# Modulation weights cut by contraction chunks, with the vector tables loaded ahead of the ring

**Profile.** One profiled execution on the slowest core, in us unless ns is written; L12 is line 12 of the kernel. 1 busy time (PEld: TensorE's weight loads), 2 busy tenths in 40 slices (PEclk: granted clock), 3 DMA queues, 4 the chain that ended last, 5 costly groups with the idle time before them and its releaser, 6 DMA issues. The chain is left out here.

```text
span 1721.1 us, 20139 instructions
## 1 busy us (share of the span) xinstructions
PE 1529.2 (89%) x8000; PEld 891.9 (52%) x8000; DVE 565.4 (33%) x1443; ACT 258.1 (15%) x579; POOL 3.8 (0%) x6
## 2 busy tenths in 40 slices
PE   4999999989889989595969999999897997996868
PEld 2756788764444444242438477878553543442424
DVE  2368236353611121111133862452615121111112
ACT  2034122030000000000030432220200000000001
POOL 0000000000000000000000000000000000000000
PEclk8999999999989999798989999999998999998979
DMA  9653622938999999999895346338489999999991
GB/s 373 260 199 137 267 110 87 390 154 341 419 432 409 411 430 432 430 429 432 345 368 214 150 153 251 147 133 361 176 347 420 430 408 423 430 430 431 431 419 75
DMA packets 48710, 545.86 MB, mean 317 GB/s; under 512 B 12704, under 2 KB 13472, under 8 KB 15584
## 3 DMA queue, kind: packets, MB, share of 16 engines
q1 hardware_dynamic: 39488, 539.95, 75.6%
q10 hardware_dynamic: 9120, 4.53, 1.0%
HBM read 542.06 MB, written 2.40 MB: 316 GB/s over the span
## 5 line engine op out<-in xcount | busy, mean ns | idle before, releaser
L858 PE MATMUL ps<-ring,arena 128*64 128x512 f32 (+2 forms) x1632 | 373.1, 641 | 62.8 <-DMA ring<-exp_w_dram 36.1
L858 PEld LDWEIGHTS ps<-ring,arena 128*64 128x64 f32 (+2 forms) x1632 | 115.5, 133 | 281.7 <-issue 280.2
L878 PE MATMUL ps<-ring,arena 128*32 128x512 f32 (+2 forms) x768 | 199.6, 662 | 28.3 <-DMA arena<-exp_w_dram 16.3
L858 PE MATMUL ps<-arena 128*32 128x512 f32 (+1 forms) x480 | 189.7, 660 | 9.1 <-DMA ring<-exp_w_dram 9.1
L671 PE MATMUL ps<-hT,ring 128*128 128x256 f32 x768 | 171.4, 379 | 0.0
L671 PEld LDWEIGHTS ps<-hT,ring 128*128 128x128 f32 x768 | 144.1, 190 | 19.4 <-issue 1.0
L878 PE MATMUL ps<-arena 128*64 128x512 f32 (+1 forms) x288 | 124.0, 651 | 26.8 <-DMA ring<-exp_w_dram 26.8
L671 PE MATMUL ps<-arena,ring 128*128 128x256 f32 x640 | 144.6, 380 | 2.9 <-ACT arena L1064 1.6
L671 PEld LDWEIGHTS ps<-arena,ring 128*128 128x128 f32 x640 | 118.8, 190 | 19.0 <-issue 2.7
L632 PE MATMUL ps<-ring,hT 128*128 128x512 f32 (+1 forms) x320 | 119.7, 534 | 1.9 <-DVE hT L1227 1.9
L819 PEld LDWEIGHTS ps<-arena 128*128 128x128 f32 x896 | 107.6, 197 | 24.9 <-issue 19.0
(11 more groups left out here) (282 smaller groups left out, 1377.7 us busy)
## 6 DMA issues: line engine op xcount, KB each, us to landing
ring<-exp_w_dram SPq DMA_DIRECT2D x148, 2048.0 KB, 18.7
ring<-front_dram SPq DMA_DIRECT2D x58, 2048.0 KB, 8.8
arena<-exp_w_dram SPq DMA_DIRECT2D x47, 2048.0 KB, 19.4
ring<-front_dram SPq DMA_DIRECT2D x2, 1152.0 KB, 16.2
ring<-front_dram SPq DMA_DIRECT2D x2, 1024.0 KB, 18.2
ring<-front_dram SPq DMA_DIRECT2D x2, 640.0 KB, 27.2
xT<-x_in_dram SPq DMA_DIRECT2D x1, 1024.0 KB, 4.9
arena<-lru_gate_w_dram ACTq DMA_DIRECT2D x4, 256.0 KB, 6.4
```

What stands on the lines that cost most here:

```text
L858: last = mm(ps[c, h, :], xTg[:, 4 * part + k, c], w[i][:, k, h * 512:(h + 1) * 512], start=False, stop=True, skip_group_check=True)
L878: last = mm(ps[c, 2 + h, :], actT[:, f, c], w[i][:, f, h * 512:(h + 1) * 512], start=f == 0, stop=f == 3)
```

**Old kernel.**

- median of 3 runs: 1724.07 us (1723.03 to 1724.4)
- profiled execution: 1722.77 us, span 1721.1 us
- PE busy: 1529.2 us (89%)
- DVE, ACT busy: 565.4 us, 258.1 us
- DMA: 545.86 MB, mean 317 GB/s
- mean granted TensorE clock: 0.946

**Computes.**

```python
def _modulation(cond, w, b):
    m = jax.nn.silu(cond) @ w + b              # (1, 1024) @ (1024, 6144)
    return jnp.split(m[:, None, :], 6, axis=-1)

def _modulate(x, g, shift, scale):
    return _rmsnorm(x, g) * (1.0 + scale) + shift
# in each layer, for both groups:
sh1, sc1, g1, sh2, sc2, g2 = _modulation(c, p['ada_w'], p['ada_b'])
mix = _latent_mixers(_modulate(xs, p['norm1'], sh1, sc1), p, ...)   # opens with h @ w_in
xs = xs + g1 * mix
xs = xs + g2 * _moe(_modulate(xs, p['norm2'], sh2, sc2), p)         # top 4 of 32 experts
```

**Modification.** A position of a modulation round now holds 256 rows of 2048 columns. The products of two contraction chunks wait for one slot and release it; the semaphore `ada_mm` counts four releases a round. `vec` and `row` are issued ahead of the ring's first positions in place of behind the fourth. ScalarE's modulation of the first sub-layer's `hT` stands ahead of its seven loads (gate weights, caches, router weights) in place of behind them.

```diff
-                    return ada_mm, r + 1
+                    return ada_mm, 4 * r + pos - S_ADA[r] + 1
...
+                load_vectors(sp_, 0)
                 for pos in range(RING):
                     load_early(sp_, 0, pos)
-                    if pos == 3:
-                        load_vectors(sp_, 0)
...
                     def ada_products(r, bank):
-                        slots = [arrived(pe, S_ADA[r] + j) for j in range(4)]
                         for k in range(KC):
+                            if k % 2 == 0:
+                                slot = arrived(pe, S_ADA[r] + k // 2).rearrange("p (k n) -> p k n", k=2)
                             for j in range(4):
                                 last = mm(ps[32 * j:32 * j + 32, bank, :], cT[:, k, :],
-                                          slots[j][:, k * 512:(k + 1) * 512], start=k == 0, stop=k == KC - 1)
-                        last.then_inc(ada_mm, 1)
+                                          slot[:, k % 2, j * 512:(j + 1) * 512], start=k == 0, stop=k == KC - 1)
+                            if k % 2:
+                                last.then_inc(ada_mm, 1)
...
+                    modulate(0, A1, 0)      # ScalarE, moved up from behind the loads
+
                     act.wait_ge(lruw_zero, 1)
                     for j in range(2):
...
-                        act.wait_ge(ada_mm, r + 1)          # ScalarE's modulation(r, bank)
+                        act.wait_ge(ada_mm, 4 * r + 4)
...
-                    dve.wait_ge(ada_mm, 1)
+                    dve.wait_ge(ada_mm, 4)
...
-            front[S_ADA[r] + j] = blocks(a["ada_w"], (4 * r + j) * 512, 512)
+            front[S_ADA[r] + j] = blocks(a["ada_w"][:, 2 * j * P:2 * (j + 1) * P], r * 2048, 2048)
```

More of the change, by code:

```diff
@@ L938, in _, with modulate @@
                     A(sp[:, 16:24], sp[:, 8:16], ACT.Ln, bias=one_col).then_inc(sp_ln, 1)
+                    def modulate(i, scale, shift):
+                        act.wait_ge(mod_rdy, 1 + 2 * i)
+                        for k in range(KC):
+                            act.wait_ge(hraw[i], k + 1)
+                            A(hT[:, k, P:NT], hT[:, k, P:NT], ACT.Identity, bias=modT[:, shift + k, 1:2],
+                              scale=scale[:, k, 1:2]).then_inc(h_a[i], 1)
+                    modulate(0, A1, 0)
                     act.wait_ge(lruw_zero, 1)
@@ L950, in _ @@
                         "o (k p) n -> p (o k) n", p=P)).then_inc(ld_rw, 16)
[L952 to L959, removed]
                     def win_evac(u):
```

**After the run.** New time over old: 0.9972, so close to no change.

The changed kernel takes 1718.94 us (median of 8 runs, 1716.92 to 1719.42). The kernel before, in 8 runs, takes 1723.82 us. The ratio is 0.9972, 95% interval 0.9961 to 0.9983: about 4.9 us faster. The profiled execution of the changed kernel took 1716.92 us, which is the fastest of its eight.

What follows compares the result with a forecast made beforehand. Layer 0's opening was taken as bound by loading; starting products slot by slot should bring the projection 4.9 to 5.8 us earlier, about 5.4 us off 1724.1, giving 1718.7 us, range 1716.0 to 1721.2.

Steps and rivals of the forecast that it cites:

- its main link: Layer 0's opening: a quarter of the modulation products starts with each slot, ending at 30.3 to 32.0 us instead of 36.85.
- the sum: Whole kernel: projection 4.9 to 5.8 us earlier, surviving to the end as about 5.4 us off 1724.1.
- The main cause: Layer 0's modulation products: only the last 16 stand behind the last slot, ending at 30.3 to 32.0 us instead of 36.85.
- The bound behind the products: Layer 0's first projection: slot 4 lands only at about 33.5 us, so it starts between 33.5 and 34.4.
- the tail: Layer 0, from the products' end to the first projection: stays 2.4 us, giving 32.7 to 34.4 us without slot 4.
- The tables ahead of the ring: Layer 0's opening loads: 0.52 MB of vectors, now ahead of the ring, take 1.2 us at 419 GB/s.
- a warm-up moved into the projection: Layer 0's projection: if TensorE's clock stays low, some warm-up moves there, at most the 2.7 us it cost the products.
- its 5.4 us: Whole kernel: the expected saving, about 5.4 us off 1724.1, from layer 0's earlier projection.
- The vectors were priced only as a cost: Layer 0's opening: the vectors ahead of the ring were charged 1.2 us of loading.
- right that they are not needed soon: ScalarE's later loads: needed only tens of microseconds afterwards.
- The forecast's way to slower: ScalarE's loads come late, latent products wait some 9 us, giving about 1728 us; chance of slower 0.03.
- Layer 1, forecast to give nothing: Layer 1's opening: products already start without waiting for a slot, so no gain is expected there.

**Why the prediction came out.**

The kernel was forecast at 1718.7 us, within 1716.0 to 1721.2, and took 1718.94; the chain of reasons held in its main link, and three terms of it were off. That the number came within 0.3 us is partly luck: the projection began earlier than any time in the forecast, the clock then cost 1.7 us that the sum had not subtracted, and 1.0 us of the lead in the profiled executions came from a stage that the change does not touch.

**The main cause: the modulation products of layer 0 no longer wait for all their weights.** The forecast had them end at 30.3 to 32.0 us instead of 36.85; they end at 30.24, because the products of each quarter of the contraction now start when that quarter's load has landed. With the changed kernel made to wait for all four slots again, and nothing else put back, the products started at 28.75 us, the projection ended at 58.47 instead of 53.22, and the kernel took 1724.85 us, no faster than before. That run also released its slots late. With the products started slot by slot but all four slots released together after the last, and ScalarE's loads put ahead of its modulation, the ring's next loads went out at 32.00 us instead of 16.65, and the projection still started at 34.67 us, where it was 39.28 before the change. So the early start does not hang on slots that are released earlier. What the early release is worth to the whole time was not measured by itself.

**The bound behind the products: the next slot.** The forecast had slot 4, the first of the projection, land at about 33.5 us and end the tail. The projection starts at 33.18 after a wait of 1.46 us for that slot. The start is 6.1 us earlier, where 4.9 to 5.8 was forecast: the last products ran at the full clock (1.92 us), so the copy and transposes behind them were done before the slot was there, and the slot landed 0.3 us sooner than reckoned. The tables ahead of the ring, reckoned at 1.2 us, cost the slots 0.8: with them behind the fourth slot again, its products started at 27.54 us instead of 28.32.

**The term that was left out of the sum: the clock.** The forecast named a warm-up moved into the projection, at most 2.7 us (the products' loss to the clock before, 9.59 us against 7.05, is 2.5), but its 5.4 us did not subtract any. The projection began at a granted clock of 0.64 and its first 64 matmuls took 20.04 us instead of 18.32, so that at its end 4.4 us were left of the 6.1. With products that nothing reads placed in the waits, the clock stayed at 1.00 and the same matmuls took 18.35 us. The Trainium skill, "TensorE: Matmul & The Clock Gate", section "HAM oscillation — how this bites in real kernels", tells of the same pattern: work on a tile that is shorter than the wait for the next one leaves each following tile to start at the low clock. The trace agrees in part: behind waits of 2.21 and 2.22 us the second and third slots' products took 2.63 and 3.41 us, but the fourth's, behind 1.43 us, ran at the full clock in 1.92.

**The vectors were priced only as a cost.** The forecast charged them to the slots and gave them no gain. Most of the gain hangs on them: VectorE begins with a wait for them and then has 5.8 us of work before it can copy the products. With the vectors put back behind the fourth slot, the copy came at 33.57 us instead of 30.32, the projection ended at 57.05 instead of 53.22, which takes back 3.8 of the 4.4 us, and the kernel took 1722.62 us, a ratio of 0.9993 (0.9983 to 1.0002) to the kernel before.

**ScalarE's loads: right that they are not needed soon, wrong about where the danger lies.** The forecast's way to slower was that the loads would come too late for their readers. They did not: TensorE waits for none of them. But in the place they had before, ahead of ScalarE's own modulation, they would have made the change a loss: with that one part put back the kernel took 1743.0 us. Issuing one load of 128 KB then held ScalarE for 30.15 us in layer 0 and 14.91 us in layer 1, and in layer 0 TensorE waited 9.17 us for ScalarE's half of `hT`, the modulated activations that the projection reads. With the slots released together after the last product, the same order of loads took 1719.46 us, since the hold fell to 14.43 and 0.68 us. In the changed kernel the hold is still there (14.65 us) but behind the modulation, where nothing waits.

**Layer 1, forecast to give nothing, shows no gain of its own.** Its products take 7.05 us before and after, and its opening is the same chain, about 5.4 us earlier (862.67 against 868.03 at the layer's start). Of these, 4.4 us are the opening's; the rest came in the router's stage of layer 0, between the router's products and the first expert products. First the kernel before, then the changed one:

```profile
363.06 4.41 PE L786 MATMUL ps<-hT,rw 128*32 128x256 f32 x16 [3.56 <-DVE hT L1227]
...
372.91 5.47 PE L819 MATMUL ps<-arena 128*128 128x128 f32 x32 [1.34 <-DVE arena L1553]
...
380.54 1.94 PE L858 MATMUL ps<-ring,arena 128*64 128x512 f32 x8
```

```profile
358.68 4.86 PE L788 MATMUL ps<-hT,rw 128*32 128x256 f32 x16 [3.56 <-DVE hT L1229]
...
369.16 3.84 PE L821 MATMUL ps<-arena 128*128 128x128 f32 x32 [1.34 <-DVE arena L1555]
...
375.17 2.37 PE L860 MATMUL ps<-ring,arena 128*64 128x512 f32 x10
```

The lead is 4.4 us at the first of these rows and 5.4 at the last. The 32 matmuls between them ran at a granted clock of 1.00 instead of 0.68. They took 3.84 us as well in the run that was slowest, with ScalarE's loads ahead of its modulation, and 5.46 us with the slots released together, so nothing ties that 1.0 us to the change. The median of the runs moved by 4.9.

**What to carry to other kernels.**

Lay the first weights out so that each load holds whole contraction steps for all outputs; then only the last load's share of the products stands behind the last load. Before counting the gain, follow every engine that takes part in the step after it: here VectorE's first wait (the vectors) and ScalarE's issue of unrelated loads each could take back most or all of it. A buffer that is released earlier starts its next load earlier, and an engine that issues other loads at that moment may be held by it, so work that others wait for goes ahead of its issues.

**What the hardware showed that was not expected.**

Issuing a load of 128 KB on ScalarE's queue, right behind the two of the gate weights, took 0.68 to 0.95 us in layer 1 when no ring load was issued beside it, 14.43 us while the early slots were still landing, and 30.15 us when four further ring loads were issued from 17.50 to 32.67 us as well. What sets the length of the hold stays open: in the changed kernel, with the ring running on, it was 14.65 us in layer 0 and 7.70 in layer 1. The Trainium skill, "DMA: Bandwidth & Descriptors", section "Issuing engines are not separate DMA queues", says that loads started by different engines interleave on the same 16 DMA engines, and that the time a sequencer spends on starting one is usually small beside the transfer. The second half does not hold here, since the issue alone took 30.15 of the 36.6 us to that load's landing; the first was not tested by itself.

The clock moved within one run of products: four blocks of 16, with waits of 2.21, 2.22 and 1.43 us between them, took 1.92, 2.63, 3.41 and 1.92 us. The slow blocks fell elsewhere in other runs: 1.92, 1.92, 1.92 and 3.55 us with the vectors behind the fourth slot, 1.92, 3.19, 1.92 and 3.00 with the slots released together. An estimate that takes one clock for such a stretch can be off by 1.5 us a block.
